# Differential attention on eight cores: nine query weights in hand, later biases, raw x in the score stage, direct heads turned earlier

**Profile.** One profiled execution on the slowest core, in us unless ns is written; L12 is line 12 of the kernel. 1 busy time (PEld: TensorE's weight loads), 2 busy tenths in 40 slices (PEclk: granted clock), 3 DMA queues, 4 the chain that ended last, 5 costly groups with the idle time before them and its releaser, 6 DMA issues.

```text
span 718.8 us, 8829 instructions; the slowest of 8 cores (710.4 to 718.8 us)
## 1 busy us (share of the span) xinstructions
PE 655.5 (91%) x3356; PEld 550.6 (77%) x3356; DVE 566.6 (79%) x625; ACT 354.6 (49%) x444; POOL 117.1 (16%) x61
## 2 busy tenths in 40 slices
PE   6799999999978688899989999997999999999993
PEld 3677787888866455699879988986898999997872
DVE  3688888999976577977798877766689897997776
ACT  3434345555544452366434434464574554667662
POOL 0000000000012111322362220110225323231000
PEclk9999999999998999999999999999999999999998
DMA  8999997898148983446653563664696999838971
GB/s 243 295 306 334 330 327 242 273 317 279 67 144 253 318 270 112 151 132 203 219 198 89 198 218 105 183 198 133 238 304 263 304 282 332 294 136 290 290 297 59
DMA packets 41228, 165.74 MB, mean 231 GB/s; under 512 B 4833, under 2 KB 5089, under 8 KB 30561
## 3 DMA queue, kind: packets, MB, share of 16 engines
q1 hardware_dynamic: 41186, 165.18, 70.0%
HBM read 164.11 MB, written 1.05 MB: 230 GB/s over the span
## 4 chain that ended last, share of the span: by engine, by line
PE 55%; DMA 19%; DVE 18%; ACT 3%; issue 2%; SPq 1%; POOL 0%; DVEq 0%; POOLq 0%; ACTq 0%
PE psA L1450 12%; PE psA L1385 10%; DMA ada<-ada_T 8%; PE psA L1308 8%; PE psB L1308 8%; PE psB L1541 5%; PE psB L1413 4%; DMA wq_raw<-w_q 4%; DMA wv_raw<-w_vo 4%; PE psB L1369 3%; DMA wg_raw<-w_g 3%; PE psA L1326 2%; DVE wq_lo L893 2%; DVE wv_lo L893 2%; DVE wg_lo L893 1%
## 5 line engine op out<-in xcount | busy, mean ns | idle before, releaser
L663 ACT ACTIVATE wg_hi<-wg_raw 128x512 fp32r<-128x512 f32 x64 | 40.2, 630 | 89.2 <-PE psB L1413 63.5
L1040 DVE SCALAR_TENSOR_TENSOR ada<-ada,c_row 128x2048 f32<-128x2048 f32 x32 | 73.2, 2286 | 8.2 <-DMA ada<-ada_T 8.0
L893 DVE TENSOR_TENSOR wg_lo<-wg_raw,wg_hi 128x512 fp32r<-128x512 f32 x64 | 57.1, 894 | 14.6 <-ACT wg_hi L663 14.2
L1450 PE MATMUL psA<-attn_T_hi,x_cols_hi 128*128 128x512 f32 x192 | 65.7, 342 | 2.6 <-DVE attn_T_lo L893 1.8
L1249 POOL TENSOR_TENSOR x_cols_raw<-x_cols_raw,key_rstd 128x1024 f32<-128x1024 f32 x16 | 42.8, 2672 | 155.2 <-DMA x_cols_raw<-x_cols 155.2
L1450 PE MATMUL psA<-attn_T_lo,x_cols_hi 128*128 128x512 f32 x192 | 66.3, 345 | 0.0
L1450 PE MATMUL psA<-attn_T_hi,x_cols_lo 128*128 128x512 f32 x192 | 66.2, 345 | 0.0
L893 DVE TENSOR_TENSOR wv_lo<-wv_raw,wv_hi 128x2048 fp32r<-128x2048 f32 x24 | 56.4, 2349 | 8.2 <-ACT wv_hi L703 8.1
L1385 PE MATMUL psA<-hT_hi,q_tilde_hi 128*128 128x384 f32 (+5 forms) x192 | 56.5, 348 | 2.6 <-DVE scores L995 2.4
L1385 PE MATMUL psA<-hT_lo,q_tilde_hi 128*128 128x384 f32 (+5 forms) x192 | 55.7, 344 | 0.0
L1385 PE MATMUL psA<-hT_hi,q_tilde_lo 128*128 128x384 f32 (+5 forms) x192 | 55.6, 344 | 0.0
(11 more groups left out here) (179 smaller groups left out, 1684.2 us busy)
## 6 DMA issues: line engine op xcount, KB each, us to landing
ada<-ada_T SPq DMA_DIRECT2D x32, 1024.0 KB, 14.6
wv_raw<-w_vo SPq DMA_DIRECT2D x32, 1024.0 KB, 7.8
wq_raw<-w_q SPq DMA_DIRECT2D x32, 512.0 KB, 6.5
wg_raw<-w_g SPq DMA_DIRECT2D x64, 256.0 KB, 3.9
ada_gate<-ada_T SPq DMA_DIRECT2D x16, 1024.0 KB, 7.2
xT<-x_T SPq DMA_DIRECT2D x16, 512.0 KB, 16.4
wkd_raw<-w_kd SPq DMA_DIRECT2D x32, 256.0 KB, 12.0
wk<-w_k SPq DMA_DIRECT2D x16, 512.0 KB, 6.4
```

Of the source, the lines that this page charges most:

```text
L663: nc.scalar.activation(wg[e % 2][0][:], wg_raw[e % 3][:], ACT.Copy).then_inc(wg_hi_ready, 1)
L893: nc.vector.tensor_tensor(to, full, hi.bitcast(F32), ALU.subtract).then_inc(ready, 1)
L1040: nc.vector.scalar_tensor_tensor(out=ada[n % 4][:], in0=ada[n % 4][:], scalar=1.0, in1=c_row[:], op0=ALU.mult, op1=ALU.mult, accum_out=mod ...
L1450: last = nc.tensor.matmul(psA[:, to + P * jb0:to + P * (4 * half + 4)], xc[d % 2][a][:, kt, :], aT[b][:, attn_row(4 * half, kt), jb0 % 4:4 ...
```

**Starting point.**

| | before |
|---|---|
| time, median of 3 (lowest to highest) | 722.21 us (720.39 to 723.56) |
| the profiled execution's own time | 720.56 us |
| its span on the slowest core | 718.8 us |
| TensorE busy in the span | 655.5 us (91%) |
| VectorE busy | 566.6 us (79%) |
| ScalarE busy | 354.6 us (49%) |
| GpSimd busy | 117.1 us (16%) |
| read from HBM | 164.11 MB, 230 GB/s over the span |

**Reference program.**

```python
mod = silu(c) @ ada_w + ada_b                  # shift, scale, gate
h = rmsnorm(x, norm_g) * (1 + scale) + shift
q, k, v, g = split(h @ w_in)                   # q, k: 8 heads x 2 maps x 128; v: 8 x 256
s = q @ k.T / sqrt(128) - slope[head] * dist   # masked where dist < 0
p = softmax(s)
attn = p[:, :, 0] - lam * p[:, :, 1]
o = rmsnorm(attn @ v, subln_g) * (1 - lam_init)
y = (o.reshape(S, 2048) * silu(g)) @ w_out
return rmsnorm(x + gate * y, final_g)
```

**Change tried.**

- Query weights: nine raw buffers in place of four, all nine loaded in the key stage; from the 18th on four are used in turn. The first `w_k` and `w_g` tiles are loaded before the query stage, and the alibi rows and one tile of x in the key stage. `w_g` has five raw buffers in place of three.
- The biases and row maxima of the direct maps move from the query stage into score units 0 to 2, their exponentials into units 0 to 2; one factor of each head is multiplied on ScalarE and not on GpSimd.
- Units 0 to 5 take x unscaled. The score tiles are multiplied by the keys' norms in unit 5 and get the alibi bias in unit 6, both on VectorE; ScalarE copies the tiles of unit 0. GpSimd scales only the last four tiles of x, and the ring of x has three buffers in place of four.
- The gate's 64 steps are spread 9, 8, 7, 8, 10, 7, 7 and 8 over the units.
- Drain: direct heads are transposed at places 0 to 3 and not 4 to 7, mixing uses three banks of PSUM and not two, and the first half weighing of x is cut in two parts.
- The attention's norm weights (`subln_g`) are multiplied into the output weights as these are split, and not into the gate. `c` is loaded a second time for the gate's dots. The loads of the residual and the final weights come behind the output weights.

```diff
-G_UNIT = 8
+G_COUNT = (9, 8, 7, 8, 10, 7, 7, 8)
 HD = H // 2
 MAPS = 2 * HD
 PAIRS = 2 * (H - HD)
 KSTEPS = 2 * KT
 HALF = D // 2
 WK_SLOTS = 4
-WQ_SLOTS = 4
-XS_SLOTS = 4
+WQ_SLOTS = 9
+WQ_LATE = 4
+WQ_TURN = 2 * WQ_SLOTS
+XS_SLOTS = 3
 RAW_SLOTS = 4
 WIDEN = KT + RAW_SLOTS
 KB = 1024
-DOT_STEP = (1, 2, 3, 4, 4, 5, 6, 7, 8, 8, 9, 10, 11, 12, 13, 14)
-GATE_MULT_AT = 6
+DOT_STEP = (3, 4, 4, 5, 6, 6, 7, 8, 8, 9, 10, 11, 11, 12, 13, 14)
+WG_SLOTS = 5
...
+RAW_UNITS = 6
+RAW_K = 2 * RAW_UNITS
...
-UNIT_WORK = (("s", 0), ("g", 0), ("q", 0), ("e", 0), ("s", 1), ("s", 2), ("g", 1), ("h", 0), ("q", 1), ("v", 0), ("l", 0), ("g", 2), ("e", 1), ("s", 3), ("s", 4),
-             ("g", 3), ("q", 2), ("c", 0), ("g", 4), ("e", 2), ("s", 5), ("s", 6), ("h", 1), ("g", 5), ("q", 3), ("l", 1), ("v", 1), ("g", 6), ("e", 3), ("s", 7), ("c", 1), ("g", 7))
+UNIT_WORK = (("s", 0), ("g", 0), ("b", 0), ("q", 0), ("s", 1), ("s", 2), ("e", 0), ("g", 1), ("b", 1), ("h", 0), ("q", 1), ("v", 0), ("l", 0), ("g", 2), ("e", 1), ("s", 3), ("g", 3), ("s", 4),
+             ("g", 4), ("b", 2), ("q", 2), ("c", 0), ("g", 5), ("e", 2), ("s", 5), ("g", 6), ("b", 3), ("s", 6), ("h", 1), ("g", 7), ("q", 3), ("l", 1), ("v", 1), ("g", 8), ("s", 7), ("c", 1), ("g", 9))
+BIASED_IN = ((0, 1, 2, 3), (4, 5), (6, 7))
+EXP_IN = ((0, 1), (2, 3, 4), (5, 6, 7))
+INVERTED_IN = ((), (0, 1), (2, 3))
+COMBINED_IN = ((), (), (0,), (1,), (2, 3))
...
-SPREAD_AT = (5, 7)
+SPREAD_AT = (8, 10)
+DIAG_AT = 6
...
-WEIGH_PLACE = 9
-DRAIN = len(LAST) + 5
+WEIGH_PLACE = 8
+DRAIN = len(LAST) + MIX_LAG + 1
+MIX_BANK = (2, 0, 1)
...
-    xs_ring = [at(f"x_keys{i}", kb, [P, S]) for i, kb in enumerate((44, 56, 16, 12))]
+    xs_ring = [at(f"x_keys{i}", kb, [P, S]) for i, kb in enumerate((44, 56, 16))]
...
-    c_row = at("c_row", 198, [P, D])
+    c_row = at("c_row", 60, [P, D])
     c_one = at("c_one", 110, [1, D])
-    wq_raw = [at(f"wq_raw{i}", 154 - 4 * i, [P, HALF]) for i in range(WQ_SLOTS)]
...
+    wq_raw = [at(f"wq_raw{i}", kb, [P, HALF]) for i, kb in enumerate((154, 150, 146, 142, 130, 126, 122, 118, 114))]
...
+    c_again = at("c_again", 198, [P, D])
...
+    def wq_slot(e):
+        return e % WQ_SLOTS if e < WQ_TURN else (e - WQ_TURN) % WQ_LATE
+    def wq_last(e):
+        return max(i for i in range(e) if wq_slot(i) == wq_slot(e))
...
             def load_wq(e):
                 if e < WQ_SLOTS:
-                    sp.wait_ge(h_lo_ready, KT + e + 2)
-                else:
-                    sp.wait_ge(wq_lo_ready, e - WQ_SLOTS + 1)
-                sp.dma_start(wq_raw[e % WQ_SLOTS][:], w_q[e // KT, e % KT]).then_inc(wq_loaded[e % WQ_SLOTS], 16)
+                    sp.wait_ge(h_lo_ready, KT + (e + 1 if e < 4 else e + 3) + 1)
+                else:
+                    sp.wait_ge(wq_lo_ready, wq_last(e) + 1)
+                if e >= 4:
+                    sp.wait_ge(wq_loaded[e % 4], 16 * (e // 4))
+                sp.dma_start(wq_raw[wq_slot(e)][:], w_q[e // KT, e % KT]).then_inc(wq_loaded[e % 4], 16)
...
                 if n < WK_SLOTS:
-                    sp.wait_ge(mod_dotted, KSTEPS)
+                    sp.wait_ge(mod_dotted, KSTEPS - 2)
...
+                elif e < WG_SLOTS:
+                    wait_k_step(sp, KSTEPS - 1)
+                else:
+                    sp.wait_ge(wg_lo_ready, e - WG_SLOTS + 1)
+                sp.dma_start(wg_raw[e % WG_SLOTS][:], w_g[e // KT, e % KT]).then_inc(wg_loaded[e % WG_SLOTS], 16)
...
-                if 7 <= k < 7 + WQ_SLOTS:
-                    load_wq(k - 7)
-            wait_k_step(sp, KSTEPS - 1)
+                if k == 4:
+                    sp.dma_start(alibi[:], alibi_in).then_inc(alibi_loaded, 16)
+                if k == 5:
+                    load_xs(1)
+                if 6 <= k < 10:
+                    load_wq(k - 6)
+                if k >= 12:
+                    load_wq(k - 8)
+            load_wq(8)
+            for n in range(WK_SLOTS):
+                load_wk(n)
+            sp.wait_ge(mod_dotted, KSTEPS)
             sp.dma_start(ahead[:], ahead_in).then_inc(ahead_loaded, 16)
+            for e in range(3):
+                load_wg(e)
             for e in range(WQ_SLOTS, KSTEPS):
                 load_wq(e)
-                if e in (10, 12):
-                    load_xs((e - 10) // 2)
-                if e == 14:
-                    sp.dma_start(alibi[:], alibi_in).then_inc(alibi_loaded, 16)
-                if e in (16, 19, 28, 30):
-                    load_wk((16, 19, 28, 30).index(e))
-                if e in (22, 24, 26):
-                    load_wg((e - 22) // 2)
+                if e == 13:
+                    load_xs(0)
+            load_wg(3)
+            load_wg(4)
             load_xs(2)
             load_xs(3)
...
+            load_xs(4)
...
-                if 1 <= u and 2 * u + 5 < KT:
-                    load_xs(2 * u + 4)
-                    load_xs(2 * u + 5)
                 for kind, n in in_unit(u):
-                    if kind == "g" and n + 3 < G_STEPS:
-                        load_wg(n + 3)
-                    if kind == "l" and u == 0:
-                        load_xs(n + 2)
+                    if kind == "g" and n + WG_SLOTS < G_STEPS:
+                        load_wg(n + WG_SLOTS)
+                    if kind == "l" and n + 3 < KT:
+                        load_xs(n + 3)
...
-            for place in range(4):
+            for place in range(len(LAST)):
                 for n in last_gate_steps(place):
-                    if n + 3 < G_STEPS:
-                        load_wg(n + 3)
+                    if n + WG_SLOTS < G_STEPS:
+                        load_wg(n + WG_SLOTS)
             load_wv(1)
+            load_ada_g(0)
             load_xc(1)
+            load_wv(2)
             load_wv(3)
-            load_wv(2)
-            load_ada_g(0)
+            sp.dma_start(c_again[:], c_in.broadcast_to((P, D))).then_inc(c_loaded, 16)
...
-                if i == WIDEN + 5:
-                    sp.wait_ge(pv_done, KT)
-                    sp.dma_start(x_res[:], x_own).then_inc(x_res_loaded, 16)
-                    sp.dma_start(final_row[:], final_in.broadcast_to((P, D))).then_inc(final_loaded, 16)
                 load_wv(i)
+            sp.dma_start(x_res[:], x_own).then_inc(x_res_loaded, 16)
+            sp.dma_start(final_row[:], final_in.broadcast_to((P, D))).then_inc(final_loaded, 16)
...
             def round_h(k):
-                act.wait_ge(h_scaled, k + 1)
+                if k < RAW_K:
+                    act.wait_ge(xs_loaded[xs_slot(k)], 16 * xs_use(k))
+                else:
+                    act.wait_ge(h_scaled, k - RAW_K + 1)
...
+            def scale_direct(h):
+                act.wait_ge(d_inv, 2 * h + 2)
+                nc.scalar.activation(scd[2 * h + 1][:], scd[2 * h + 1][:], ACT.Copy, scale=row_inv[:, 1, 2 * h + 1:2 * h + 2]).then_inc(d1_scaled, 1)
+            def copy_scores(i):
+                act.wait_ge(sc_ps, i + 1)
+                if i == 0:
+                    act.wait_ge(d_ps, MAPS)
+                width = P * (JB_ORDER[i] + 1)
+                nc.scalar.activation(tile_sc(JB_ORDER[i]), tile_ps(i, width), ACT.Copy).then_inc(sc_copied, 1)
...
+                if i == KT + 1:
+                    act.wait_ge(subln_scaled, 1)
+                scale = 1.0 if i < KT else subln[:, i % 2:i % 2 + 1]
+                nc.scalar.activation(w_out_or_v(i)[0][:], wv_raw[slot][:], ACT.Copy, scale=scale).then_inc(wv_hi_ready, 1)
...
+                if place < HD:
+                    take_direct_hi(place)
                 if 0 <= place - MIX_LAG < JB:
                     take_mixed_hi(LAST[place - MIX_LAG])
-                if 0 <= place - 4 < HD:
-                    take_direct_hi(place - 4)
-                if place == 3:
...
+                if d == 2:
+                    act.wait_ge(c_loaded, 32)
+                    nc.scalar.activation(c_again[:], c_again[:], ACT.Silu).then_inc(c_act_ready, 1)
...
+                if i < KT:
+                    low(w[1][:], wv_raw[raw_slot(i)[0]][:], w[0][:], wv_lo_ready)
+                else:
+                    nc.vector.scalar_tensor_tensor(out=w[1][:], in0=wv_raw[raw_slot(i)[0]][:], scalar=subln[:, i % 2:i % 2 + 1], in1=w[0][:].bitcast(F32),
+                                                   op0=ALU.mult, op1=ALU.subtract).then_inc(wv_lo_ready, 1)
...
+                if u == 0:
+                    return
...
+                if u == 1:
+                    dve.wait_ge(sc_copied, i - 7)
+                elif u == RAW_UNITS:
+                    bias_scores(j)
+                    dve.wait_ge(sc_rescaled, 8 + j + 1)
+                else:
+                    dve.wait_ge(sc_taken, i - 15)
+                nc.vector.tensor_tensor(tile, ps, tile, ALU.add).then_inc(sc_taken, 1)
+                if u == RAW_UNITS - 1:
+                    scale_scores(j)
+            def scale_scores(j):
+                if j == 0:
+                    dve.wait_ge(rstd_row_ready, 2)
```

(121 more changed lines are left out.)

62 lines of the change are left out of this document (26 added, 36 removed).

**Predicted.** It took the query stage as bound by the loads of the query weights. Its terms, 15 + 3.5 + 3 + 3 + 1 - 4 = 21.5 us off 722.2, gave 701, taken as 702 us, 8 times in 10 between 693 and 713.

**After the run.**

| | before | after |
|---|---|---|
| time, median of 4 (lowest to highest) | 722.88 us (720.39 to 725.11) | 702.87 us (701.78 to 704.46) |
| the profiled execution's own time | 720.56 us | 704.46 us |
| its span on the slowest core | 718.8 us | 702.3 us |
| TensorE, VectorE, ScalarE, GpSimd busy | 91, 79, 49, 16% | 93, 80, 52, 10% |

What follows compares the result with a forecast made beforehand.

Steps and rivals of the forecast that it cites:

- main term: Query stage: with nine weights in hand and other loads moved, steps 0 to 21 end earlier, saving about 15 us.
- Queries, forecast 15 us: Query steps 0 to 21 need 30 us of matmuls from 205 plus about 4 us, ending at 239 to 242 us.
- Direct maps as before: Direct maps after the query steps go on as before, since each waits for its own eviction.
- Biases, forecast 3.5 us: Way into the score stage: three biases at 1.14 us leave it, 3.5 us less.
- GpSimd's scaling, forecast 3 us: Between 365 and 386 us TensorE loses 2.9 us and some clock beside busy GpSimd; ScalarE takes that work, 3 us less.
- VectorE's passes, forecast 4 us lost: Score units: VectorE gets 15 us more work, mostly in idle time; two late passes fall into one unit each, costing 4 us.
- Drain, forecast 3 us: In the drain TensorE idles 6.1 of 31 us; direct heads turned early should win back 3 us.
- Projection, forecast 1 us: Projection: with two loads moved behind its weights, it may win 1 us.
- The strongest way to the other side: VectorE bounds the score units, costing 15 us; first unit and key stage stall 12 more: 734 us; chance of slower 0.04.

**Why the prediction was right, and where its terms were off.**

It forecast 702 us; 702.87 were measured. The main cause of the measured outcome is the query weights' loads: with nine weights in hand and 3 MB of other loads moved away, the time from the first query matmul to the first direct map fell from 49.3 to 38.2 us, and with both undone in the changed kernel it was 49.1 us again and the kernel took 712.61 us. The mechanism of the main term is right; that the whole came within 1 us is partly luck. The gains at the queries and in the score units were forecast too large, those in the drain and the projection too small, and two changes were not forecast: the query steps began 1.8 us earlier, for a reason that no run isolates, and the stage of weighing x took 2.1 us more. Unless said otherwise, lengths are medians of the eight cores.

- **Queries, forecast 15 us.** The mechanism holds, the size was too large: the stage lost 11.1 us, 12.9 with its earlier start. The forecast read one core, where the stage took 52.1 us, the longest of the eight (47.3 to 52.1); the longest load in the chain of waits there took 8.71 us, not 7.84. It counted 30 us of matmuls at full pace and 4 us of other work, 34 in all, and these steps took 38.2. TensorE was busy for 35.8 us of them on the slowest core, 4.9 of it with other work, and waited for low parts for 2.3. What the forecast left out is that a weight is split only when one of three split buffers is free, so that 1.07 us of ScalarE and 1.23 us of VectorE, and what stands before them in VectorE's list, can hold up a step. Its end of the steps at 239 to 242 us came out (240.0) only because they began 3 us earlier than the 205 us it reckoned from. Of the 11.1 us, 8.0 are waits for query weights (10.3 before, 2.3 after); the granted clock rose from 0.97 to 1.00 (on the core that was read from 0.93), worth about 1.5 us (an estimate, 0.03 of 49.3 us). The Trainium skill, "TensorE: Matmul & The Clock Gate", section "Part 1: The HAM clock gate", has two levels, 1.2 GHz for an idle or cold TensorE and 2.4 GHz for a warm one. The traces agree: these steps had less than the full level only where TensorE stood idle for loads, for 4.22 us before the matmul at 216.18 us in the trace before.
- **Which part of the prefetch did it.** The forecast took weights in hand and moved loads as one. With four in hand alone the stage takes 43.9 us, with the moved loads alone put back 38.7. Nine in hand give nearly all of it.
- **Direct maps as before.** Right: 40.2 us from the first direct map to the first score tile, before and after.
- **Biases, forecast 3.5 us.** Too large. In the trace before, the three biases stand behind the first score tile, so the gain falls into the first score unit: it went from 26.2 to 24.3 us, 2.6 less when one more gate step of 0.7 us is allowed for. The granted clock there was 0.93 in the trace before and is 1.00 after.
- **GpSimd's scaling, forecast 3 us.** The unit that lay between 369 and 395 us in the trace before fell from 26.1 to 22.3 us, 3.8 less. In the trace before, VectorE's subtraction on 512 columns took 2.84 us there instead of its usual 0.69, while GpSimd scaled two tiles in 6.10 us. TensorE's waits in that unit, 2.4 us before, are gone, and its granted clock rose from 0.93 to 1.00 on the core that was read; three cores that had the full clock before took only 24.5 to 24.6 us. That GpSimd is the reason is read from the two traces and was not isolated.
- **VectorE's passes, forecast 4 us lost.** Right: with them left out units 5 and 6 took 4.5 us less together. But the biases, GpSimd's scaling and these passes should have made the seven units 2.5 us shorter in all, and they grew by 3.5, from 163.1 to 166.6 us. Counted from 0, unit 1 took 1.5 us more with as many gate steps as before, and unit 4, with ten gate steps, 3.2 us more, of which two more steps explain 1.4. What holds these two up stays open.
- **Drain, forecast 3 us.** Too small: 6.8 us, and with the old drain put back all 6.8 return in that stage (3.7 us of the kernel's time). The forecast took half of the idle time of one window, and that part is nearly right: TensorE's waits in the stage fell from 6.4 to 2.7 us, and the transposes' waits for VectorE went nearly all. What it put at nothing is the granted clock, which was 0.94 in this stage before and with the old drain put back, and is 1.00 now: about 3.2 us (an estimate, 0.06 of 53.7 us). The core that it read was the only one with the full clock there, and its stage, 51.2 us, the shortest.
- **Projection, forecast 1 us.** Too small: 3.8 us. With the loads of the residual and the final weights put back, the projection took 48.3 us as before. TensorE's waits in the trace before add up to 3.6 us there, 3.0 of them for the splitting of output weights, and the forecast took the stage as nearly bound by matmuls; these small waits were nearly the whole loss, and the loads' doing.
- **Not forecast: a new wait.** After the drain the third block of x lands 16 us after its issue, behind 4 MB of loads issued just before it, the second load of `c` among them, and TensorE waits for such a block for 2.7 us (0.5 before). The four other kernels with the new drain and the same order of loads show it too, with 2.1 to 3.0 us; with the old drain and its order of loads it was 0.8. So part of what the earlier stages won is given back there. With VectorE's two passes left out, which made units 5 and 6 faster by 4.5 us, and the second block of x loaded earlier, that wait was 8.2 us, the stage took 154.8 us in place of 149.0, and the kernel took 703.64 us, no less than 702.87. The Trainium skill, "DMA: Bandwidth & Descriptors", section "Queues, rings and completion order", says that each DMA engine consumes a ring's descriptors in ring order; by that rule the block's turn comes when what was issued before it on the same queue has been taken up, and the trace agrees: the gate row issued 0.5 us ahead of it landed 15.2 us after its issue, 1.3 us before the block.

The strongest way to the other side, that VectorE becomes the bound of all score units and that the first unit and the key stage stall, did not come: VectorE is near full in units 5 and 6 only, the first unit took 1.9 us less and the time up to the queries 1.8 us less.

**What to carry to other kernels.**

Before a stage that is bound by loads, count the bytes that must arrive after it has begun, and move them, or take weights in hand, into an earlier stage that leaves DMA idle; a deeper ring and a shorter list of loads hide the same wait, so don't add their gains. When several stages are shortened at once, look for the load whose landing is fixed by the queue ahead of it and not by its consumer: it takes back what the stages before it gained. Read the granted clock beside the idle time, and on more than one core: in the drain here it was worth about as much as the waits, and the one trace that was read did not show it. Loads that are needed last go last in the list, even if a few microseconds of waiting look too small to matter.

**What the runs showed of the hardware.**

- VectorE slowed down beside GpSimd in some of its operations on two tiles of SBUF: the subtraction on 128x512 that splits a gate weight took 0.69 us as a median before and up to 2.84 us in the trace read, the latter while GpSimd worked for 6.10 us on two tiles of 128x1024. After the change the multiplication of a 128x896 score tile took 1.90 us during a scaling on GpSimd (2.39 us for 128x1024), and 1.09 us without one on core 0. Where one operand lay in PSUM nothing of it was seen: 17 subtractions on 128x512 for `q_tilde_lo` beside GpSimd, on the eight cores before, took 0.68 us as a median and 0.69 at most.
- Waits cost more than their length where the granted clock fell with them: in the stage of last unit and drain it was 0.94 with 6.4 us of waits and 1.00 with 2.7 us (medians of the cores); in the 16 us around the wait of 8.9 us for a block of x it was 0.73.
- 512 KB took 16.01 us and 21.92 us from issue to landing in the middle of a burst of 1 MB loads; the shortest of four such loads between 465 and 505 us of the latter trace took 4.2 us.
